# Dense SwiGLU products split into two 64-row halves that fill two accumulators in turn

## What was changed

`by_row_halves` runs the products of an item twice over. In the first phase the rows 0 to 63 of every product go to one accumulator and rows 64 to 127 go to the other; after a wait on TensorE's own semaphore `row_swap`, the second phase runs the halves that are left, with the accumulators exchanged. For gate-up the two accumulators are those of the two token tiles, for down those of the two output halves. The order of the phases alternates from item to item. The first gate-up block, the second last down block (whose two tiles run separately) and the last one keep their 128-row products; the first gate-up block gets one small product in each item that increments `row_swap`, so that the count fits.

```diff
--- before.py
+++ after.py
@@ -1427,6 +1427,22 @@
                 mm(out_, lhsT=xh, rhs=wl, start=False, stop=False)
                 return mm(out_, lhsT=xl, rhs=wh, start=False, stop=last)
 
+            def by_row_halves(n, r, swapped, products):
+
+                for phase in range(2):
+                    for outs, x_, w_, first, last in products:
+                        for rows in range(2):
+                            side, half = rows ^ phase ^ swapped, slice(rows * 64, (rows + 1) * 64)
+                            done = mm(outs[side], lhsT=x_[side][half], rhs=w_[side][half], start=first and phase == 0, stop=last and phase == 1)
+                    if phase == 0:
+                        done.then_inc(S("row_swap"), 1)
+                        pe.wait_ge(S("row_swap"), count(r, 3, n + 1))
+                return done
+
+            def triples(outs, xh, xl, wh, wl, first, last):
+
+                return [(outs, xh, wh, first, False), (outs, xh, wl, False, False), (outs, xl, wh, False, last)]
+
             def gate_up(b, r=None):
 
                 if b > 1:
@@ -1449,14 +1465,17 @@
                                 pe.wait_ge(S("x1_low"), kx // 2 + 1)
                             last = mm(PS[:, t, :], lhsT=xlo[:, kx, x_], rhs=whi[:, j, k * W:(k + 1) * W], start=False, stop=(kx == KD - 1))
                         last.then_inc(S("through"), 1)
+                        mm(PS[:, 2, 0:P], lhsT=identr[:, :], rhs=identr[:, :], start=True, stop=True, skip_group_check=True).then_inc(S("row_swap"), 1)
                         continue
                     pe.wait_ge(S("lows"), count(r, 3, FFN0 + n + 1))
+                    products = []
                     for k in range(KH):
-                        for t in range(NT):
-                            x_ = slice(t * P, (t + 1) * P)
-                            last = three(PS[:, gu_bank(b) + t, :], xhi[:, h * KH + k, x_], xlo[:, h * KH + k, x_], whi[:, j, k * W:(k + 1) * W],
-                                         wlo[:, j, k * W:(k + 1) * W], h == 0 and k == 0, h == 1 and k == KH - 1)
-                    last.then_inc(S("through"), 1)
+                        w_ = slice(k * W, (k + 1) * W)
+                        products += triples([PS[:, gu_bank(b) + t, :] for t in range(NT)],
+                                            [xhi[:, h * KH + k, t * P:(t + 1) * P] for t in range(NT)],
+                                            [xlo[:, h * KH + k, t * P:(t + 1) * P] for t in range(NT)],
+                                            [whi[:, j, w_]] * NT, [wlo[:, j, w_]] * NT, h == 0 and k == 0, h == 1 and k == KH - 1)
+                    by_row_halves(n, r, h, products).then_inc(S("through"), 1)
 
             def down(b, r=None, tiles=range(NT)):
 
@@ -1473,6 +1492,16 @@
                         if t + hh == 1:
                             last.then_inc(S("projected"), 1)
                     last.then_inc(S("through"), 1)
+                    return
+                if len(tiles) == NT:
+                    products = []
+                    for kk in range(2):
+                        cols = [slice(kk * D + hh * HD, kk * D + (hh + 1) * HD) for hh in range(2)]
+                        for t in tiles:
+                            x_ = slice(t * P, (t + 1) * P)
+                            products += triples([PS[:, 4 + 2 * t + hh, :] for hh in range(2)], [hhi[:, kk, x_]] * 2, [hlo[:, kk, x_]] * 2,
+                                                [whi[:, j, c] for c in cols], [wlo[:, j, c] for c in cols], b == 0 and kk == 0, False)
+                    by_row_halves(n, r, b % 2, products).then_inc(S("through"), 1)
                     return
                 for kk in range(2):
                     for t in tiles:
```

## What the kernel has to compute

```python
def swiglu(h, w_gate_up, w_down):
    g, u = jnp.split(h @ w_gate_up, 2, axis=-1)
    return (jax.nn.silu(g) * u) @ w_down

hf = rms_norm(x, ffn_norm[l])                  # x: (256, 1024) f32
if l % 2 == 0:
    x = x + swiglu(hf, dense_w_gate_up[l // 2], dense_w_down[l // 2])   # 1024 x 7168, 3584 x 1024
else:
    x = x + moe_ffn(hf, moe_router[l // 2], moe_w_gate_up[l // 2], moe_w_down[l // 2])
```

## Where the time went without the edit

| | before |
|---|---|
| time, median of 3 runs | 1437.85 us (1433.63 to 1437.93) |
| the profiled execution's own time | 1437.9 us |
| its span | 1436.2 us |
| TensorE (PE) busy | 1429.5 us |
| TensorE weight loads (PEld) busy | 1201.6 us |
| VectorE (DVE) busy | 1201.5 us |
| ScalarE (ACT) busy | 964.5 us |
| TensorE's share of the chain that ended last | 97% |
| DMA, mean over the span | 308 GB/s |

### One profiled run, no edit

The page is one execution under the profiler, slowest core; times in us unless marked ns, Lnnn a source line. Parts: engine busy times, 40 slices in busy tenths (PEclk is TensorE's granted clock), DMA queues, the critical chain, the costliest instruction groups (busy, mean ns, idle before and its releaser), DMA issues.

```text
span 1436.2 us, 19955 instructions
## 1 busy us (share of the span) xinstructions
PE 1429.5 (100%) x6802; PEld 1201.6 (84%) x6802; DVE 1201.5 (84%) x1106; ACT 964.5 (67%) x839; POOL 98.3 (7%) x146
## 2 busy tenths in 40 slices
PE   9999999999999999999999999999999999999999
PEld 8998888888988888888888888888888888888887
DVE  6486888877686698988988898988888888898897
ACT  7465444444684577777777777777777777777775
POOL 3010000000022020000000000000000000000000
PEclk9999999999999899999999999999999999999999
DMA  9454655565345599999999999999999999999995
GB/s 332 145 176 146 212 198 175 181 209 167 112 148 191 203 378 391 374 377 394 383 365 393 388 358 393 392 369 373 393 378 368 393 390 352 396 390 376 377 393 201
DMA packets 212592, 442.93 MB, mean 308 GB/s; under 512 B 16372, under 2 KB 56760, under 8 KB 212544
## 3 DMA queue, kind: packets, MB, share of 16 engines
q1 hardware_dynamic: 208640, 430.18, 82.3%
q0 software_dynamic: 3888, 12.13, 2.8%
q10 hardware_dynamic: 16, 0.00, 0.0%
HBM read 434.88 MB, written 7.37 MB: 308 GB/s over the span
## 4 chain that ended last, share of the span: by engine, by line
PE 97%; DVE 2%; ACT 0%; POOL 0%; issue 0%; POOLq 0%; DVEq 0%; ACTq 0%
PE PS L1720 21%; PE PS L1721 21%; PE PS L1724 21%; PE PS L1426 5%; PE PS L1428 5%; PE PS L1427 5%; PE PS L1157 4%; PE PS L1213 2%; PE PS L1205 2%; PE PS L1207 2%; PE PS L1264 1%; PE PS L1270 1%; PE PS L1267 1%; PE PS L1187 1%; PE PS L1709 1%; PE PS L1712 1%
## 5 line engine op out<-in xcount | busy, mean ns | idle before, releaser
L1874 DVE TENSOR_TENSOR wlo<-ring,whi 128x2048 fp32r<-128x2048 f32 x334 | 764.1, 2292 | 96.5 <-ACT whi L792 94.4
L792 ACT ACTIVATE whi<-ring 128x2048 fp32r<-128x2048 f32 x334 | 640.3, 1918 | 186.5 <-PE PS L1724 176.4
L1720 PE MATMUL PS<-whi,xhi 128*128 128x512 f32 x864 | 340.8, 394 | 0.0
L1721 PE MATMUL PS<-whi,xlo 128*128 128x512 f32 x864 | 336.6, 390 | 0.0
L1724 PE MATMUL PS<-wlo,xhi 128*128 128x512 f32 x864 | 231.0, 389 | 0.0
L1724 PEld LDWEIGHTS PS<-wlo,xhi 128*128 128x128 f32 x864 | 162.1, 188 | 33.9 <-DVE wlo L1874 0.2
L1721 PEld LDWEIGHTS PS<-whi,xlo 128*128 128x128 f32 x864 | 162.4, 188 | 32.4
L1720 PEld LDWEIGHTS PS<-whi,xhi 128*128 128x128 f32 x864 | 162.3, 188 | 32.4
L1720 PE MATMUL PS<-whi,hhi 128*128 128x512 f32 x440 | 171.9, 391 | 0.0
L1721 PE MATMUL PS<-whi,hlo 128*128 128x512 f32 x440 | 171.3, 389 | 0.0
L1724 PE MATMUL PS<-wlo,hhi 128*128 128x512 f32 x440 | 117.8, 390 | 0.0
(11 more groups left out here) (381 smaller groups left out, 1631.5 us busy)
## 6 DMA issues: line engine op xcount, KB each, us to landing
ring<-in_moe_w_gate_up SPq DMA_DIRECT2D x448, 512.0 KB, 6.8
ring<-in_moe_w_down SPq DMA_DIRECT2D x224, 512.0 KB, 6.7
ring<-in_dense_w_gate_up SPq DMA_DIRECT2D x56, 512.0 KB, 4.6
ring<-in_dense_w_down SPq DMA_DIRECT2D x28, 512.0 KB, 4.3
ring<-in_a_w_in SPq DMA_DIRECT2D x12, 768.0 KB, 7.5
ring<-in_mem_w_kv SPq DMA_DIRECT2D x4, 1024.0 KB, 6.0
ring<-in_a_w_out SPq DMA_DIRECT2D x4, 1024.0 KB, 5.1
ring<-in_b_w_out SPq DMA_DIRECT2D x4, 1024.0 KB, 5.0
```

What stands on the lines that cost most here:

```text
L792: nc.scalar.activation(whi[:, j, :], ring[:, h * SLOT:(h + 1) * SLOT], ACT.Copy).then_inc(S("highs"), 1)
L1720: mm(out_, lhsT=xh, rhs=whi[:, j, c0:c0 + HD], start=begin, stop=False)
L1721: mm(out_, lhsT=xl, rhs=whi[:, j, c0:c0 + HD], start=False, stop=False)
L1874: v.tensor_tensor(wlo[:, j, :], ring[:, h * SLOT:(h + 1) * SLOT], whi[:, j, :].bitcast(F32), ALU.subtract).then_inc(S("lows"), 1)
```

## Expected

The prediction took TensorE to bound the dense stage. From 1438 us it added 13 us for 38 mid-item waits and took off 2 us for fixed cost given back by the pairs: 1449 us, range 1428 to 1475.

## On the chip

The kernel now needs 0.94% more time.

The changed kernel takes 1448.55 us (median of 4 runs, 1447.62 to 1449.87) against 1437.03 us before (median of 4, 1433.63 to 1437.93): the ratio is 1.0094, with a 95% interval of 1.0080 to 1.0108. It is slower by some 11.5 us.

The account below looks back on a forecast made before the run.

Parts of the forecast that it names:

- TensorE bounds the stage, so every loss reaches the end: Dense stage: TensorE is busy throughout 230 to 300 us, so whatever it gains or loses goes straight to the end.
- A pair of 64-row products costs what one of 128 rows did: Changed gate-up and down items: 912 products become pairs streaming side by side, each pair 0.22 to 0.23 us.
- a second stream of weight loads: Changed items: two loads per pair need about 0.22 us, just under the 0.227 us of a product.
- The pairs give back some of the fixed cost: 912 changed products, about 0.017 us fixed cost each: -6 to +3 us in all, -2 us in the sum.
- The wait costs 0.3 to 0.4 us: Middle of each of 38 items: product tail of 0.16 us, semaphore, weight load of 0.188 us; 38 x 0.35 = 13 us.
- The sum: Whole kernel: 1438 + 13 - 2 = 1449 us, with a chance of 0.60 of being slower.
- The way to a faster kernel: Changed items: fixed 0.017 us vanishes, 15 us back; waits of 0.2 us cost 8 us: 1431 us; chance of faster 0.25.
- The other tail: Changed items: row halves do not run together, 207 us more plus the waits, 1658 us; chance one in ten.

## Looking back

### Why the prediction held, and where its terms were off

The main cause of the slowdown is the wait in the middle of each weight item, in which TensorE lets its own pipeline run empty and fills it again. It costs 0.37 us, 38 times, 14.1 us of a stage that TensorE alone bounds. Four measurements carry this. With the exchange and its wait left out, but with all 64-row products kept (each accumulator then got one row half twice), the kernel took 1434.9 us against 1433.7 us before, and the dense stage, the stretch of the changed products, 230.4 us against 230.1. With two swaps per item, a swap being that wait and the exchange of accumulators behind it, the stage grew by another 14.1 us over the changed kernel's 243.9 us. With the 128-row products put back and the wait kept, it took 244.3 us. With the swaps of the 12 down items moved so that their waits were over when met, it took 239.4 us, 4.5 us or 12 x 0.37 less than in the changed kernel.

**TensorE bounds the stage, so every loss reaches the end.** Right. The stage grew by 13.84 us and the span by 11.4 us; the difference is a stage that began 0.64 us earlier, and 1.7 us that the clock took less during the expert routing, some 100 us after the stage. Nothing in the stage took the loss up, but for the 0.8 us that TensorE had once waited for VectorE.

**A pair of 64-row products costs what one of 128 rows did.** Right: pairs start 0.227 us apart, as single products did. The forecast took a second stream of weight loads as bearable, since short transposes, each with a load, came every 0.11 us. In the changed trace loads do come in twos every 0.227 us. The Trainium skill says in "TensorEngine Tiling (Array Packing)", section Key Properties, that different tiles of the array can load weights and multiply in parallel; the trace agrees, with two products in each row of 0.39 us.

**The pairs give back some of the fixed cost.** This is a term that was mis-sized: -2 us in the sum, from a fixed cost of 0.017 us a product and a range of -6 to +3 us. It gave nothing back: without the wait the stage was 0.3 us longer than before, not shorter, and up to 0.8 us if a wait for VectorE that came out 0.5 us shorter in that run is counted. The pairs start at the distance of single products, 0.227 us, so the split had no gain to pay for the wait.

**The wait costs 0.3 to 0.4 us.** The size was nearly right (0.35 forecast, 0.37 measured). The forecast added the tail of the last product, 0.16 us, to a weight load of 0.188 us that comes before the next product. The tail is there: by the trace the last product ends at 303.34 us and the next starts at 303.40, which is 0.16 + 0.06 = 0.22 us late. The load does not show as a gap: the first load and the first product of the second phase start together at 303.40 us. The other 0.15 us come behind that start. The first pair's row is 0.50 us long, 0.11 us longer than the others, the second pair starts 0.11 us late, and the next ones some 0.003 us each. Whether the first pair is held up by its own load (303.40 us) or the second by its load (303.51 to 303.70 us), the records do not decide, and why the distances after it stay a little longer is open. So a wait on the own engine costs more than the gap that it shows.

**The sum.** 1438 + 13 - 2 = 1449 us met 1448.55 us, partly by luck: against the stage's 13.84 us the forecast of 11 us was 3 us short, 2 us of it the gain that did not come, and the earlier start and the milder clock hid that. At the same mean clock of 1.000 the two kernels are 14.1 us apart.

**The rivals.** The way to a faster kernel (the fixed cost vanishes, the wait costs 0.2 us) had both steps wrong: nothing vanished, and the wait cost 0.37 us. The other tail, that the halves do not run together, for 207 us more, did not happen, but its price was of the right order: with the halves of each item one after the other the kernel took 1587.8 us, 150 us more, and not 207 us, because the blocks overlap at their edges.

### What to carry to other kernels

Splitting a product that already fills all 128 rows into two 64-row ones brought nothing by itself here: a 64-row product of 512 columns took the time of a 128-row one, 0.227 us from start to start, and the pair, which has to stand next to each other in the program, only wins back what the split gave away. If anything makes TensorE wait for its own result, put products of other work between the increment and the wait: the same exchange cost 0.37 us when waited for at once, and nothing when six pairs of another tile stood between (fewer than six were not tried). Where one engine bounds a stage, time that stage between two landmarks in both traces, since the total also held a clock difference of 1.7 us here.

### What the runs showed of the hardware

- A wait on the own engine has an echo. After the visible gap of 0.22 us the next distance is 0.11 us longer and the eleven after it some 0.003 us each, about 0.15 us in all. With 128-row products it is much the same: 0.22 us, then 0.13 us.
- Products of different row halves do not keep to the order of the program. With the halves of an item in separate blocks, the first product of the down item (`hhi`) started at 309.14 us, ahead of gate-up products (`xhi`, `xlo`) at 309.36 and later that stand before it in the program. The Trainium skill says in "TensorE: Matmul & The Clock Gate", Part 3, that matmuls start and end in strict program order; this trace differs, and the measurement decides. The overlap was about three products deep, 0.75 us in each block of 24.
- Whether the exchange could do without its wait was not tried, because both halves would then write to one accumulator at once. The Trainium skill warns of this in "TensorEngine Tiling (Array Packing)", Gotcha 1: PSUM Pressure, where different row tiles cannot use the same PSUM bank at the same time; no run here shows it.
